# A decoder step on one core: one root per branch, weights in pieces, a re-measured static order with the gate chain first, and three key blocks in flight

## The edit

Five things change together.

- The mean squares and inverse roots of the branches ya and yb are no longer part of each gate tile (`ga`, `gb`). ScalarE has steps `sq` of their own, and GpSimd makes one root for each branch over its four tiles at once (`root`), instead of one per tile. The gate tiles' evacuations no longer wait for them, and the projection of `gb` isn't held in the plan until attention has ended.
- The weights of a chunk are loaded in four pieces (`wl`), which the plan spaces; those of chunk 1 are issued behind the key blocks 0, 3, 6 and 9 of the first row.
- The plan's durations are changed, with a later landing for DMA (`LANDS` 1.5 for 0.8), and the first three sums of a row and the roots are held back a little in the plan.
- On VectorE the lanes `score` and `gate` come ahead of `attention`, where they came behind.
- At most three key blocks are in flight, where five were (`FLIGHT`).

```diff
-SQUARED = {"pj": ("va", "ga", "gb"), "sfd": ("va", "ga")}
+SQUARED = {"pj": ("va",), "sfd": ("va", "ga")}
...
+        add("ACT", "squares", ("sq", 0, t), 0.8, ("DVE", ("sg", t)))
+        if t == NT - 1:
+            add("POOL", "root", ("root", 0), 1.2, ("ACT", ("sq", 0, t)))
...
-            if name == "gb":
-                first.append(("DVE", ("pv", H - 1, NT - 1)))
...
-            if name in ("va", "ga", "gb"):
-                add("POOL", "root", ("pj", c, t), 1.3 if name == "va" else 0.9, ("ACT", ("pj", c, t)))
-                add("DVE", "groups" if name == "va" else "scale", ("pj", c, t), 1.5 if name == "va" else 0.9,
-                    ("POOL", ("pj", c, t)))
...
-                add("Q", "weight", ("w", c + 2), 9.0, ("ACT", ("pj", c, t)))
+            if name == "va":
+                add("POOL", "root", ("pj", c, t), 1.3, ("ACT", ("pj", c, t)))
+                add("DVE", "groups", ("pj", c, t), 1.5, ("POOL", ("pj", c, t)))
+            if name in ("ga", "gb"):
+                add("DVE", "scale", ("pj", c, t), 0.8, ("POOL", ("root", c - 5)), ("ACT", ("pj", c, t)))
+            if t == NT - 1:
+                for x in range(WP):
+                    add("ACT", "weight", ("wl", c + 2, x), 0.45, ("PE", ("pj", c, t)), *([("Q", ("w", c + 2, x - 1))] if x else []))
+                    add("Q", "weight", ("w", c + 2, x), 1.5, ("ACT", ("wl", c + 2, x)))
...
+    for t in range(NT):
+        add("ACT", "squares", ("sq", 1, t), 0.8, ("DVE", ("pv", H - 1, NT - 1)))
+    add("POOL", "root", ("root", 1), 1.2, ("ACT", ("sq", 1, NT - 1)))
...
-            start = max(clock[eng], ready + (reach.get(x[1], 0.0) if eng == "PE" else 0.0))
+            hold = reach.get(x[1], 0.0) if eng == "PE" else 0.0
+            if s[0] == "gs" and s[2] < G - 1:
+                hold = EARLY_SUMS
+            if eng == "POOL" and x[1] == "root" and s[0] != "op":
+                hold = ROOT_HOLD
+            start = max(clock[eng], ready + hold)
...
-        ends[eng, s] = clock[eng] + {"Q": 0.8}.get(eng, 0.0)
+        ends[eng, s] = clock[eng] + {"Q": LANDS}.get(eng, 0.0)
...
+FLIGHT, WP, EARLY_SUMS, ROOT_HOLD, LANDS = 3, 4, 1.5, 3.0, 1.5
...
-TILE_US, KEY_US, LAG, MARGIN, SLACK, QUARTERS = 7.2, 1.65, 0.25, 0.3, 0.05, 4
-FLIGHT = 5
-DVE_LANES = "attention groups norm out scale gate sample score tail"
+TILE_US, KEY_US, LAG, MARGIN, SLACK, QUARTERS = 7.4, 1.65, 0.25, 0.3, 0.05, 4
+DVE_LANES = "score gate attention groups norm out scale sample tail"
...
+        def load_w(eng, c, x):
+
+            kcs = slice(x * KC // WP, (x + 1) * KC // WP)
+            eng.dma_start(wbuf[:, c % 2, kcs, :], w_src(c)[:, kcs, :]).then_inc(s_w[c % 2], 16)
...
-            sp.dma_start(wbuf[:, 1, :, :], w_src(1)).then_inc(s_w[1], 16)
...
+            for x in range(WP):
+                sp.wait_ge(s_k[3 * x], 16)
+                load_w(sp, 1, x)
```

More of the change, by code:

```diff
@@ L62, in add @@
         needs[eng, s] = deps
-    for eng, names in (("PE", "gate score first attention side sample project"), ("ACT", "square score exp turn sample side evacuate fetch"),
+    for eng, names in (("PE", "gate score first attention side sample project"), ("ACT", "weight square score exp turn sample side evacuate squares fetch"),
                        ("DVE", "first " + DVE_LANES), ("POOL", POOL_LANES), ("SP", "spread rows fetch gather"),
-                       ("Q", "key value weight")):
+                       ("Q", "weight key value")):
         for i, name in enumerate(names.split()):
@@ L73, in spj @@
     def spj(c):
-        weights = [("Q", ("w", c))] if c else [("Q", ("w0", x)) for x in range(QUARTERS)]
-        add("PE", "sample", ("spj", c), 1.8, *weights, *([("ACT", ("sfd", c - 1))] if c else [("DVE", ("xs",))]))
+        weights = [("Q", ("w", c, WP - 1))] if c else [("Q", ("w0", x)) for x in range(QUARTERS)]
+        add("PE", "sample", ("spj", c), 2.0, *weights, *([("ACT", ("sfd", c - 1))] if c else [("DVE", ("xs",))]))
         add("ACT", "sample", ("spj", c), 0.6, ("PE", ("spj", c)), *([("DVE", ("sfd", 4))] if c == 5 else []))
@@ L79, in sfd @@
         name = CHUNKS[c]
-        add("PE", "sample", ("sfd", c), 0.9, ("ACT", ("spj", c)))
+        add("PE", "sample", ("sfd", c), 1.0, ("ACT", ("spj", c)))
         extra = {"k": [("POOL", ("xs",))], "ga": [("DVE", ("sfd", 4)), ("SP", ("vns",))], "gb": [("DVE", ("sfd", 1)), ("SP", ("krow", NT))]}.get(name, [])
@@ L101, in sg @@
     def sg(t):
-        add("PE", "side", ("sg", t), 1.4, ("DVE", ("pj", 4, t)))
+        add("PE", "side", ("sg", t), 1.05, ("DVE", ("pj", 4, t)))
         add("DVE", "groups", ("sg", t), 1.3, ("PE", ("sg", t)))
+        add("ACT", "squares", ("sq", 0, t), 0.8, ("DVE", ("sg", t)))
+        if t == NT - 1:
+            add("POOL", "root", ("root", 0), 1.2, ("ACT", ("sq", 0, t)))
     for t in range(NT):
@@ L119, in make_plan @@
         for t in range(NT):
-            first = [("Q", ("w", c))] if c else [("DVE", ("xn", t))]
-            if name == "gb":
-                first.append(("DVE", ("pv", H - 1, NT - 1)))
+            first = [("Q", ("w", c, WP - 1))] if c else [("DVE", ("xn", t))]
             for x in range(QUARTERS):
@@ L135, in make_plan @@
             if name in ("ga", "gb"):
-                lasts = 1.5
-                deps.append(("DVE", ("sg", t)) if name == "ga" else ("DVE", ("pv", H - 1, NT - 1)))
+                lasts = 0.65
+                if name == "ga" and t < 2:
+                    deps.append(("PE", ("sg", NT - 2 + t)))
                 if t >= 2 or name == "gb":
@@ L149, in make_plan @@
                 add("SP", "rows", ("vrow", t), 0.5, ("ACT", ("pj", c, t)))
-            if name in ("va", "ga", "gb"):
-                add("POOL", "root", ("pj", c, t), 1.3 if name == "va" else 0.9, ("ACT", ("pj", c, t)))
-                add("DVE", "groups" if name == "va" else "scale", ("pj", c, t), 1.5 if name == "va" else 0.9,
-                    ("POOL", ("pj", c, t)))
-            if t == NT - 1 and c + 2 < len(CHUNKS) + 2:
-                if name == "q":
-                    add("ACT", "evacuate", ("pj", c, t), 0.5, ("PE", ("pj", c, t)))
-                add("Q", "weight", ("w", c + 2), 9.0, ("ACT", ("pj", c, t)))
+            if name == "va":
[7 more added lines that the diff above has]
+                    add("Q", "weight", ("w", c + 2, x), 1.5, ("ACT", ("wl", c + 2, x)))
             if name == "k" and t >= 1:
@@ L184, in out @@
             s = ("op", t, half) if x == last else ("op0", t, half, x)
-            project(s, TILE_US / QUARTERS, *([("DVE", ("yt", t, 1)), ("Q", ("w", 7 + half))] if x == 0 else []))
+            project(s, TILE_US / QUARTERS, *([("DVE", ("yt", t, 1)), ("Q", ("w", 7 + half, WP - 1))] if x == 0 else []))
         add("ACT", "evacuate", ("op", t, half), 0.8, ("PE", ("op", t, half)))
@@ L204, in make_plan @@
             s = ("qk", h, i)
-            add("PE", "attention", s, 0.1 + 0.22 * (i + 1), ("ACT", ("kt", NT - 1)), ("DVE", ("pj", 1, NT - 1)),
+            add("PE", "attention", s, 0.15 + 0.22 * (i + 1), ("ACT", ("kt", NT - 1)), ("DVE", ("pj", 1, NT - 1)),
                 ("ACT", ("pj", 2, NT - 1)), ("DVE", ("wt",)))
@@ L212, in make_plan @@
             s = ("ptr", h, i)
-            add("PE", "attention", s, 0.1 + 0.11 * (i + 1), ("ACT", ("qk", h, i)))
+            add("PE", "attention", s, 0.06 + 0.12 * (i + 1), ("ACT", ("qk", h, i)))
             deps = [("PE", ("pv",) + pairs[a - 3])] if a >= 3 else []
@@ L219, in make_plan @@
             deps = [("DVE", ("pv", h - 1, NT - 1))] if i == 0 and h >= 1 else []
-            add("PE", "attention", s, 0.36 * (i + 1), ("ACT", ("ptr", h, i)), *deps)
+            add("PE", "attention", s, 0.1 + 0.23 * (i + 1), ("ACT", ("ptr", h, i)), *deps)
             if i == NT - 1:
@@ L241, in make_plan @@
             late = [("DVE", ("ks", b, n)) for n in range(4 * g, 4 * g + 4)]
-            add("PE", "gate", ("gs", b, g), 1.0, *late, *([("DVE", ("ga", b - 1))] if b else []))
+            add("PE", "gate", ("gs", b, g), 1.1, *late, *([("DVE", ("ga", b - 1))] if b else []))
         used = [("Q", ("v", b - 2, hh, k)) for hh in range(2) for k in range(TOP)] if b >= 2 else []
@@ L250, in make_plan @@
             add("SP", "spread", ("qb", b), 3.0, ("DVE", ("ex", b - 1, PARTS - 1)))
-        add("PE", "score", ("bc", b), 0.3, ("DVE", ("pg", b)), ("DVE", ("sr", b)))
+        add("PE", "score", ("bc", b), 0.4, ("DVE", ("pg", b)), ("DVE", ("sr", b)))
         add("DVE", "score", ("bc", b), 1.2, ("PE", ("bc", b)), ("POOL", ("const",)))
@@ L254, in make_plan @@
         add("DVE", "score", ("mt", b), 0.9, ("PE", ("mt", b)))
-        add("PE", "score", ("mb", b), 0.3, ("DVE", ("mt", b)))
+        add("PE", "score", ("mb", b), 0.4, ("DVE", ("mt", b)))
         add("DVE", "score", ("mb", b), 0.4, ("PE", ("mb", b)))
@@ L270, in make_plan @@
             s = (f"pv{hh}", b)
-            add("PE", "score", s, 1.4, ("ACT", ("mb", b)), ("DVE", ("pv0", b)), *landed[hh])
```

(47 more changed lines are left out.)

## The program it belongs to

```python
def _layer(x, attend, g_pre, w_in, sgu_gain, sgu_w, sgu_b, g_branch_a, g_branch_b, w_out, g_post):
    h = _rms(x, g_pre)
    z = jnp.einsum('btd,df->btf', h, w_in)                  # 1024 -> 3584
    ua, va, ga, qb, kb, vb, gb = jnp.split(z, SPLIT_AT, axis=-1)   # 512 columns each
    ya, v_rows = chunk_mlp(ua, va, sgu_gain, sgu_w, sgu_b)  # gelu(u) * (tril(W) @ rms(gelu(v)) + b)
    yb = attend(q, k, v)
    ya = _rms(ya, g_branch_a) * jax.nn.silu(ga)
    yb = _rms(yb, g_branch_b) * jax.nn.silu(gb)
    y = jnp.einsum('btf,fd->btd', jnp.concatenate([ya, yb], axis=-1), w_out)   # 1024 -> 1024
    return x + _rms(y, g_post), kh, vh, v_rows
...
def moba_sample(q, k, v, cache_k, cache_v, page_table):     # the decode rows
    # all 16 blocks of 256 cached keys of the row are read (8 heads x 64)
    kmean = jnp.mean(k_full, axis=2)
    gate = jnp.einsum('bhtd,bnhd->bhtn', qf, kmean)
    _, sel = lax.top_k(gate, topk)                          # 3 blocks for each head
    # softmax over the 3 selected blocks and the new token, with ALiBi; values of those blocks alone
```

## Baseline

| what | before |
|---|---|
| median of three runs | 484.01 us |
| profiled execution, its time | 482.95 us |
| its span in the trace | 481.2 us |
| mean granted TensorE clock | 0.944 |
| busy PE / DVE / POOL / ACT | 429.7 / 283.7 / 251.9 / 124.6 us |
| DMA | 110.95 MB, mean 231 GB/s |
| key block, issue to landing (page) | median 8.2 us |
| key block, least / most issue to landing | 6.8 / 10.0 us |
| DMA share in 117 to 147 us (keys and values load) | 1.04 to 1.11 |
| output projection (L1052), first and last matmul start | 392.5 and 464.4 us |

### Its profile

How to read it: one execution, slowest core, us unless ns; L and a number is a source line. 1 busy time by engine, 2 the same in 40 slices (tenths; PEclk the granted TensorE clock), 3 DMA queues, 4 the chain that set the end, 5 groups by cost and what they waited for, 6 DMA issues and landing times.

```text
span 481.2 us, 7913 instructions
## 1 busy us (share of the span) xinstructions
PE 429.7 (89%) x2264; PEld 193.1 (40%) x2264; DVE 283.7 (59%) x749; ACT 124.6 (26%) x290; POOL 251.9 (52%) x356
## 2 busy tenths in 40 slices
PE   6979999998999979998899957997898979999983
PEld 3423543342345425553445522343332444444430
DVE  1535754485467758795657835586333776667352
ACT  2411200003134345433335450221122111000122
POOL 5867065716771448516473247755376445766120
PEclk9999999999999989999569996999798998999997
DMA  8997299958994598319990299964898169935211
GB/s 272 402 381 294 76 379 348 297 161 271 344 363 129 158 356 261 81 25 328 388 268 20 56 341 330 343 178 110 250 316 331 26 225 370 367 72 114 100 46 46
DMA packets 76698, 110.95 MB, mean 231 GB/s; under 512 B 44568, under 2 KB 45080, under 8 KB 76656
## 3 DMA queue, kind: packets, MB, share of 16 engines
q0 software_dynamic: 22576, 71.45, 42.2%
q1 hardware_dynamic: 42720, 21.14, 16.6%
q10 hardware_dynamic: 11360, 17.86, 11.3%
HBM read 106.11 MB, written 4.29 MB: 229 GB/s over the span
## 4 chain that ended last, share of the span: by engine, by line
PE 36%; DMA 23%; issue 11%; DVE 11%; POOL 11%; another core or an unknown queue 2%; ACT 2%; DVEq 2%; POOLq 1%; SPq 1%; ACTq 0%
DMA K<-in_cache_k,kidx 20%; PE PA L962 15%; PE PA L1052 7%; POOL K L823 6%; PE GB L1068 4%; DVE ksum L1497 3%; PE SB L916 2%; POOL rstd L837 2%; PE SB L1008 2%; DMA V<-in_page_table 1%; PE SB L1017 1%; POOL V L672 1%; PE PO L1029 1%; POOL rstd L836 1%
## 5 line engine op out<-in xcount | busy, mean ns | idle before, releaser
L823 POOL DMA_INDIRECT K<-in_cache_k,kidx x128 | 137.9, 1077 | 142.0 <-DVE ksum L1497 70.4
L962 PE MATMUL PA<-wbuf,hT 128*128 128x512 f32 x384 | 185.4, 624 | 0.0
L687 DVE TENSOR_TENSOR ksum<-K 128x512 f32<-128x512 f32 x128 | 87.4, 689 | 88.5 <-DMA K<-in_cache_k,kidx 80.0
L962 PEld LDWEIGHTS PA<-wbuf,hT 128*128 128x128 f32 x384 | 71.6, 198 | 92.9 <-issue 91.8
L672 POOL DMA_DIRECT2D V<-in_cache_v x128 | 76.1, 595 | 26.2 <-issue 17.3
L1052 PE MATMUL PA<-wbuf,hT 128*128 128x512 f32 x128 | 60.1, 614 | 0.1
L1068 PE MATMUL GB<-ksum,win 128*32 128x512 f32 x256 | 38.4, 662 | 17.6 <-DVE ksum L687 17.6
L1497 DVE TENSOR_TENSOR ksum<-K,qb 128x128 f32<-128x128 f32 x192 | 42.1, 287 | 11.3 <-issue 6.0
L1052 PEld LDWEIGHTS PA<-wbuf,hT 128*128 128x128 f32 x128 | 23.6, 194 | 27.8 <-issue 27.3
L836 POOL TENSOR_SCALAR rstd<-msum 128x1 f32<-128x1 f32 (+3 forms) x24 | 8.0, 333 | 47.1 <-ACT junk L1141 19.7
L962 PE MATMUL PA<-hT,wbuf 128*128 128x512 f32 x64 | 29.2, 600 | 0.0
(11 more groups left out here) (186 smaller groups left out, 378.6 us busy)
## 6 DMA issues: line engine op xcount, KB each, us to landing
wbuf<-in_w_in ACTq DMA_DIRECT2D x5, 2048.0 KB
V<-in_cache_v SPq DMA_DIRECT2D x240, 32.0 KB
V<-in_cache_v POOLq DMA_DIRECT2D x128, 32.0 KB, 2.5
wbuf<-in_w_out ACTq DMA_DIRECT2D x2, 2048.0 KB
wbuf<-in_w_in SPq DMA_DIRECT2D x4, 512.0 KB, 8.2
wbuf<-in_w_in SPq DMA_DIRECT2D x1, 2048.0 KB
K<-in_cache_k,kidx POOLq DMA_INDIRECT x128, 8.2
qb<-q_rows SPq DMA_DIRECT2D x8, 256.0 KB
```

Of the source, the lines that this page charges most:

```text
L687: eng.tensor_tensor(ksum[:, n % SUMS, :], K[:, n, 0, :], K[:, n, 1, :], ALU.add).then_inc(s_dsum, 1)
L823: pool.indirect_dma_start(K[:, n, :, :].rearrange("p r w -> p (r w)"), None, k_rows, bass.IndirectOffsetOnAxis(ap=kidx[:, b, n:n + 1], axis=0)
L962: last = pe.matmul(bank[:, :], lhs, rhs, start=(kc == 0), stop=(kc == KC - 1))
```

## Timing with the edit

New time over old: 1.0425, so slower.

The changed kernel is slower: 507.3 us against 488.15 us (medians of ten runs each), a ratio of 1.0425 with a 95% interval of 1.0371 to 1.0479.

What follows compares the result with a forecast made beforehand. TensorE was taken as the bound, the decode rows' gate chain second. Key-sum waits 7, clock 4 and tail 5 us, less 3 for weight pieces and later sums, gave 13 off 484: 471 us, range 457 to 490.

Steps and rivals of the forecast that it cites:

- the other side: Key loads: landing time stays at 6.8 us, 10 us more per row, about 505 us; slower by over 1% had chance 0.19.
- The step that failed: Key loads: three blocks in flight instead of five should cost little, the 8.2 us landing time being mostly queueing.
- TensorE's waits for key sums: TensorE, 17.6 us in ten waits: to fall by about 7 us; in the slower case, slow loads become such waits.
- gate first: VectorE, gate chain ahead of prompt attention: 2 to 3 us less per row, some 15 to 20 us over seven.
- The chance of 0.19: Whole kernel: the chance given to a result slower by over 1%.
- the roots: GpSimd: six two-instruction steps taken away, none of them in TensorE's waits; nothing counted for them.
- The clock: TensorE: three 30 us stretches at granted clock 0.82 to 0.84 lose about 15 us; about 4 us to come back.
- The tail behind TensorE's last output projection: End of kernel: last row's scores and decode tail, about 17 us, lie partly beside that projection; about 5 us less.
- the term for blocks in flight: Key loads: three blocks on their way instead of five, expected to cost little.
- the weights in pieces and the later sums: Weight loads in pieces and later sums: a cost of 3 us set against the gains.

## Review

### Why the prediction was wrong

The forecast was 471 us for a kernel of 484; the measured ratio of 1.0425 is the other side, and the reason is the one that was named for it as the strongest. In this section the kernel before and the changed kernel are compared by the timelines of GpSimd and VectorE in their profiled executions, and the experiments by their ratios to the kernel before. `ga` is the product of key sums and q, and `sr` the reduction that ends a row's selected products.

**The main cause: three key blocks in flight load a row more slowly than five, on a chain of eight rows in series, and the orders planned with three don't suit the chip either.** From its first to its last key load a row took 28.2 us with five in flight (225.9 us over eight rows) and 34.9 with three (279.3). With five in flight again, in plan and on the chip, and all else of the change kept, the kernel took 476.89 us, ratio 0.9787 (0.9676 to 0.9897). With three in flight and nothing else of the change the kernel before took 521.36 us, ratio 1.0756 (1.0641 to 1.0871).

**The step that failed: three key blocks on their way instead of five "should cost little, since the DMA engines are full while keys and values load", and the landing time "is mostly queueing".** The rate is blocks in flight divided by the landing time, so the step holds only if the landing time falls as far as their number does, to 0.6 of what it was. It fell to 0.75 or 0.8. Where GpSimd waited for an earlier key block, the wait ended 9.3 us after that block's issue with five in flight (mean of 38 waits) and 7.0 us after it with three (84 waits). With five it waited in front of 38 of 88 loads only, so these are the slower blocks; by the arrivals that the trace records for every block, with some records missing, the means are 8.2 and 6.6 us. With three it waited in front of 84 of 104 loads, and a block every 7.0 / 3 = 2.3 us is just what passed between the issues of a row's 16 blocks, 34.9 / 15 = 2.3 us; with five it was 28.2 / 15 = 1.9 us. The medians of the page, 8.2 and 5.4 us, seem to bear the step out, but they have only blocks among the last four of each row in them, 24 of 128. With three in flight the wait ended 7.6 us after the issue for the first six blocks of a row and 6.5 us for the later ones. The chain that ended last has four of decode row 2 in the changed kernel (start, us, what):

```profile
123.33 8.86 DMA K<-in_cache_k,kidx
132.46 7.70 DMA K<-in_cache_k,kidx
140.42 6.25 DMA K<-in_cache_k,kidx
146.93 5.34 DMA K<-in_cache_k,kidx
```

From 116.5 to 146.0 us the SyncE queue issued the previous row's value fetches in the same trace. Beside them this row's key blocks landed after 4.8 us (its first, issued at 120.73 us with no other key block under way) to 8.9 us, and the first one behind them after 5.3. But the slowest two of the row, 9.0 us each, are its last, issued at 152.8 and 154.7 us just behind two weight pieces of 512 KB on ScalarE's queue. That other queues' transfers make the difference is read from this, and no run took them away. The Trainium skill, page "DMA: Bandwidth & Descriptors", section "Queues, rings and completion order", says that each DMA engine goes round robin between the queues it has work for. By that rule a block beside other queues' transfers lands later; the trace agrees in direction, with up to 8.9 us beside value fetches and 9.0 us beside weight pieces, against 5.3.

I had read the DMA share of 1.04 to 1.11 before the change as proof that the engines would stay full with fewer blocks; it only said that they were full with five. Within the loads of decode row 2 the changed kernel shows this (columns: stretch, busy us of PE, PEld, DVE, ACT, POOL, then clock, DMA share, GB/s):

```profile
132.00:135.00 3.00, 3.00 (x9) 1.03 (x8) 1.50 (x3) 0.24 (x1) 1.78 (x2) 1.00 1.06 297
135.00:138.00 3.00, 3.00 (x14) 1.05 (x14) 0.00 (x0) 1.96 (x2) 0.42 (x1) 1.00 0.99 307
138.00:141.00 3.00, 3.00 (x9) 1.30 (x7) 1.50 (x3) 0.69 (x1) 1.86 (x2) 1.00 0.83 252
141.00:144.00 3.00, 0.56 (x2) 0.00 (x0) 0.69 (x1) 0.00 (x0) 1.81 (x2) 0.98 0.84 268
144.00:147.00 3.00, 2.12 (x9) 0.46 (x10) 1.00 (x2) 0.00 (x0) 1.34 (x2) 0.50 0.99 322
```

and the changed kernel with five in flight, in the same row's loads:

```profile
132.00:135.00 3.00, 3.00 (x14) 0.93 (x13) 1.20 (x3) 1.26 (x2) 2.24 (x3) 1.00 1.06 317
135.00:138.00 3.00, 3.00 (x9) 1.33 (x8) 0.96 (x2) 0.00 (x0) 2.34 (x2) 1.00 1.11 337
138.00:141.00 3.00, 3.00 (x14) 0.90 (x13) 1.38 (x2) 0.00 (x0) 2.17 (x2) 1.00 1.02 323
141.00:144.00 3.00, 3.00 (x8) 1.07 (x7) 1.39 (x2) 1.29 (x2) 2.09 (x3) 1.00 1.06 387
144.00:147.00 3.00, 2.97 (x15) 1.24 (x16) 2.05 (x5) 0.84 (x2) 2.74 (x5) 1.00 1.05 377
```

With three in flight the data rate goes from 252 to 322 GB/s and the share dips to 0.83; with five it goes from 317 to 387 and the share stays above 1. The row with three also shows TensorE busy 0.56 of 3 us in 141 to 144, waiting, and a granted clock of 0.50, the level of 1.2 GHz, in the stretch behind that.

The Trainium skill, page "DMA: Bandwidth & Descriptors", section "Anatomy of one DMA", fits a DMA from GpSimd by 2.0 us plus its bytes at 436 GB/s. By it a block of 512 KB would take an estimated 3.2 us, and three in flight would be ample. The trace differs: the 24 timed blocks took 4.3 us at least and 5.4 in the median from the start of the issue, and those that GpSimd waited for 7.0 on average, with values and weights on other queues. The measurement decides.

**The price of the other side.** The forecast's way to a slower kernel was a landing time that doesn't fall: 6.8 us and three in flight, a block every 2.3 us, 10 us more for a row, and with the gain on the chain set against it 505 us. The interval was as priced, 2.3 us from 7.0 us of landing; the row lost 6.7 us, since with five its issues came every 1.9 us and not 1.65, as I had assumed. That 505 came within 3 us of 507.3 is luck. By its own terms, 10 us in each of eight rows less a gain of 15 to 20 us, it would be 544 to 549 us. It was also to show as TensorE's waits for key sums, and these fell. What happened is that the loads took 53.4 us more over eight rows and the stretches behind them 31.7 us less: from the last load to `ga` 17.3 less, which fits last blocks that land 2.8 us sooner (8.2 and 5.4 us, the page's medians), and from `ga` to `sr` 14.4 less, by gate first. The last row's `sr` came 22.4 us later. The chance of 0.19 was too low for a term that has eight rows in series and one factor of 3 against 5 in it.

**The orders.** The forecast had nothing for what FLIGHT does through the plan, and it does much. Four kernels, all with the rest of the change, have the order of their instructions planned for three or for five blocks in flight, and three or five allowed on the chip. As ratios to the kernel before:

| | five in flight on the chip | three on the chip |
|---|---|---|
| orders planned for five | 0.9787 | 1.0489 |
| orders planned for three | 1.0327 | 1.0425 |

The wait alone costs 7.2% under the orders for five (5 to 9% by the ends of the intervals) and 0.9% under those for three, where the intervals (1.0252 to 1.0401 and 1.0371 to 1.0479) overlap. So the two parts don't add: either alone is enough to lose most of it.

With five blocks on the chip the orders for three made the loads 227.6 us over eight rows instead of 214.3, the stretch from the last load to `ga` 117.5 instead of 104.7, and the start of the last `sr` 26.2 us later. Rows 4 and 5 hold all of that. There GpSimd stood 9.44 and 13.03 us between two key loads, waiting for mean squares from ScalarE in front of inverse roots that the fixed order has there; over the whole kernel such waits were 44.8 us, against 9.8 with the orders for five. In the changed kernel, with the same orders and three blocks on the chip, there were none: the slow loads bring GpSimd to the roots late enough. The forecast counted nothing for the roots, and at three in flight that was right; what it left out is that a root among the loads holds up every load behind it when the loads get faster. TensorE stood 23.5 us for ScalarE to empty the bank of decode scores in the same run, against 9.5. These are places where time goes; no run moved the roots, so which of them costs how much stays open.

A plan with key blocks that land 1.6 us later, which fits the slow loads, gave a ratio of 1.0674. So this fitted order did not rescue three blocks; whether another would was not tried.

**Gate first was right, and about the size forecast.** I expected 2 to 3 us less for each row. With five in flight, gate first against the old ranking of VectorE's lanes made the stretch from `ga` to `sr` 92.7 us instead of 108.7 over eight rows, 2 us for each, and the time 476.89 instead of 488.91 us (ratios 0.9787 and 1.0117). In the changed kernel itself it is there too (92.9 against 107.3), under the 53.4 us that the loads lose.

**The other terms.** TensorE's waits for key sums were to fall by 7 us: they fell from 17.6 to 13.1 us with three in flight and to 4.0 with five. The clock was to give back 4 us: it didn't, for the mean granted clock was 0.944 in the profile before, 0.923 to 0.947 in the runs of the changed kernel, and 0.940 in the profile with five in flight. The tail behind TensorE's last output projection was to shrink by 5 us: the last of these matmuls started 16.8 us before the end (464.4 of 481.2), now 11.8 us (499.4 of 511.2), and 11.8 with five in flight as well; with five in flight and the old ranking it is 36.2, so that gain hangs on gate first. Without the term for blocks in flight the number of the forecast was about right: the kernel with five in flight has a ratio of 0.9787, which is 473.7 us on the 484.01 of before (by the medians, 476.89 against 482.35 us, the gain is 1.1%). But that is in part luck. The sum of 471 had 7 us of key-sum waits, where 13.6 went, 4 us of clock, where nothing came, and none of the 15 to 20 us that gate first was to save on the chain, where the ratios show some 16 us; and against 3 us for the weights in pieces and the later sums, the change without gate first and without three in flight was 1% slower than the kernel before (1.0117, 1.0039 to 1.0195).

### What to carry to other kernels

A busy share of 1 says that the present depth fills the DMA engines, not that a smaller one would. Where rows of loads lie in series on the critical chain, compare the interval between issues that each depth allows before a limit is lowered, with the landing time beside the other queues' traffic and not the shortest one. A median of landings is worth as much as the loads it has in it: here it had the last of each row, and the waits in front of the loads told of the others. And where a fixed order is planned by a model with the same constant, try the constant in the model and on the chip apart from each other: here either alone lost most of what both lost.

### What the runs showed of the hardware

The landing time of a 512 KB indirect load follows the number in flight, but less than in proportion. Where GpSimd waited for a block, the wait ended 8.7 to 9.3 us after its issue on average in the four kernels with five on the chip, and 6.5 to 7.2 us after it in the four with three. With five those are the blocks that it had to wait for, in front of about half of the loads that had one five places back. The DMA share is no measure of the rate: stretches of 3 us with a share of 1.06 moved 297 GB/s in the changed kernel, and 317 and 387 GB/s in the same kernel with five in flight.
